# Softmax normalisation moved from one VectorE product to four ScalarE activations, with new job orders on five engines

## The chip, the cores and the metric

The kernel runs on the 8 cores of one Trainium2 chip. The sequence of 2048 tokens is cut into 8 pieces of 256, one for each core; the cores do not speak to each other. The metric is the device time in microseconds of the slowest core; the median of the runs stands for a kernel.

## The reference

One layer of a hybrid decoder trunk, all in float32, D = 1024, sequence 2048:

```
h = x @ w_in                            # 1024 x 2304, split in u_pool, g_pool, q, k, v, g_attn
y_pool = (pool_w . (trailing mean of u over 2, 4, 8, 16 tokens - u)) * pool_scale * silu(g_pool)
scores = q k^T / 8 + T5 bias            # 8 heads, 2 KV heads, window 128, blocks of 128 queries
probs  = softmax([scores, sink])        # a learned sink per head, dropped after the softmax
y_attn = (probs v) * silu(g_attn)
out    = layer_norm(2^0.25 * x + [y_pool, y_attn] @ w_out)
```

What matters here is the softmax: exp(score - maximum), the sum over keys and sink, and the product of each of the 128 x 128 exponentials of a head with one over its query's sum.

## The kernel before, in words

**Numbers.** Each float32 operand of a matmul is split in a high part (rounded to the format that TensorE takes) and a low part (the rest), and each product is three matmuls. The high part is a copy by ScalarE, the low part a subtraction by VectorE or GpSimd. For weights these are the jobs `split`.

**Weights.** They come in 26 pieces of 128 x 1024: 18 tiles of the input projection (`TILES`, line 48: k, q0, q1, v, u3, a0, a1, q2, q3, u2, u1, u0, a2, a3, p3, p2, p1, p0; u for the pooled values, a and p for the two gates) and 8 of the output projection. The first four come with the input ("head"), in eight steps over the contraction. The others, 4 to 25, are loaded by SyncE's queue (`load_w`, line 362) into a ring of four stages: load i waits until the low part of i - 4 has been made. The split parts lie in a ring of six, so ScalarE's `split(i)` (line 628) waits for TensorE's tile i - 6. Which engine makes a low part: GpSimd for 5 to 8, 11 to 13, 15 to 17, VectorE for the others, before and after the change.

**Tiles.** `tile(name, half)` (line 458) is half of the contraction of one tile, 12 matmuls. The result lies in one of four PSUM banks and is taken out by ScalarE and VectorE (`take`). A tile's bank is free when the one four places before it in `ITEMS` (line 59) has been taken out.

**Attention.** There are four units n = 0 to 3 (`UNITS`, line 70): two blocks of queries by two groups of four heads; units 0 and 1 need q0 and q1, units 2 and 3 q2 and q3. For each unit TensorE makes two scores jobs (line 489), VectorE adds scale and bias (`bias`, `add`), folds the window's two ends (`merge`, line 832) and takes the maximum (`max`, line 846); ScalarE makes four exponentials with their sums (`exp`, line 681); VectorE makes the reciprocal of the four sums (`total`, line 852) and multiplies (`norm`, line 859); TensorE transposes (line 505), ScalarE copies the high part (`high`), VectorE makes the low part (`low`) and the parts of the band's corner (`rest_high`, `rest_low`), GpSimd the band (`band_high`, `band_low`); TensorE multiplies by the values (`weigh`, line 516), ScalarE and VectorE add two halves (`copy`, `sum`), VectorE applies the gate (`gate`), and ScalarE and GpSimd split the result (`mix`). There is one buffer `probs` for all units: exponential n + 1 waits for transpose n. The values' copies `v_rest`, needed by the first `weigh`, are ScalarE's job `double`.

**Pooling.** GpSimd makes the window sums (`window`), VectorE subtracts the token (`pooled`), ScalarE and GpSimd split, TensorE applies the map (`linear`), VectorE gates (`gated`), ScalarE and GpSimd split again. `maps` splits the four maps; it needs the table, a load of constants. The position bias goes through memory: a row is made on TensorE, stored (`row`) and read back shifted (`bias`).

**Order.** Each engine runs its jobs in the order that is written out for it, lines 85 to 122; every wait is a semaphore, so an engine that waits holds up all jobs behind it. SyncE's loads go in `SYNC_ORDER`, and a load that waits holds up the later ones. After the jobs TensorE runs five parts of the output projection, VectorE the residual, statistics and layer norm.

Of the kernel before, what the change touches and what calls it, by code (L numbers as in the profile page):

```python
# [15 lines left out]
ALU = mybir.AluOpType  # L16
ACT = mybir.ActivationFunctionType
# [3 lines left out]
P = 128  # L21
# [13 lines left out]
GQ = HEADS // KV  # L35
# [47 lines left out]


SYNC_ORDER = jobs("""
    weights.4 weights.5 weights.6 row table weights.7 bias weights.8 weights.9 weights.10
    weights.11 weights.12 weights.13 weights.14 weights.15 weights.16 resid weights.17
    weights.18 weights.19 weights.20 weights.21 weights.22 weights.23 weights.24 weights.25 norm
""")
TENSOR_ORDER = jobs("""  # L90
    tile.u3.0 tile.u3.1 tile.a0.0 scores.0.0 values tile.a0.1 scores.0.1 tile.a1.0 tile.a1.1
    tile.q2.0 tile.q2.1 scores.1.0 tile.q3.0 tile.q3.1 scores.1.1 transpose.0 tile.u2.0
    tile.u2.1 tile.u1.0 scores.2.0 tile.u1.1 tile.u0.0 transpose.1 scores.2.1 tile.u0.1 weigh.0
    tile.a2.0 tile.a2.1 scores.3.0 tile.a3.0 tile.a3.1 transpose.2 scores.3.1 tile.p3.0
    tile.p3.1 weigh.1 tile.p2.0 linear.3 linear.2 tile.p2.1 tile.p1.0 transpose.3 tile.p1.1
    weigh.2 tile.p0.0 linear.1 tile.p0.1 linear.0 weigh.3
""")
SCALAR_ORDER = jobs("""
    split.4 split.5 take.k split.6 take.q0 take.q1 take.v split.7 take.u3 values split.8 take.a0
    split.9 split.10 exp.0 split.11 take.a1 take.q2 split.12 high.0 take.q3 split.13 split.14  # L100
    exp.1 take.u2 double maps pooled.3 high.1 split.15 split.16 take.u1 copy.0 exp.2 pooled.2
    take.a2 split.17 tail split.18 take.a3 high.2 take.u0 split.19 take.p3 mix.0 copy.1 exp.3
    pooled.1 gated.3 take.p2 high.3 take.p1 mix.1 pooled.0 gated.2 copy.2 split.20 gated.1
    take.p0 split.21 mix.2 copy.3 gated.0 split.22 split.23 mix.3 split.24 split.25
""")
VECTOR_ORDER = jobs("""
    split.4 take.k take.q0 take.q1 constants bias.0.0 add.0.0 values bias.0.1 add.0.1 take.a0
    merge.0 max.0 split.9 split.10 bias.1.0 total.0 add.1.0 norm.0 take.q2 bias.1.1 pooled.3
    add.1.1 take.a1 merge.1 low.0 max.1 take.q3 rest_high.0 rest_low.0 total.1 bias.2.0 norm.1
    add.2.0 split.14 bias.2.1 add.2.1 low.1 merge.2 pooled.2 max.2 rest_high.1 maps rest_low.1  # L110
    total.2 bias.3.0 norm.2 add.3.0 take.a2 sum.0 bias.3.1 gate.0 add.3.1 pooled.1 merge.3
    split.18 max.3 take.a3 take.p3 low.2 gated.3 rest_high.2 total.3 pooled.0 norm.3 sum.1
    rest_low.2 take.p2 gate.1 gated.2 low.3 rest_high.3 rest_low.3 take.p1 sum.2 gated.1
    split.19 take.p0 gate.2 gated.0 split.20 split.21 tail sum.3 gate.3 split.22 split.23
    split.24 split.25
""")
GPSIMD_ORDER = jobs("""
    split.5 split.6 split.7 split.8 window.3 split.11 split.12 band_low.0 split.13 band_high.0
    window.2 split.15 band_low.1 band_high.1 pooled.3 window.1 split.16 pooled.2 window.0
    band_high.2 mix.0 band_low.2 gated.3 split.17 pooled.1 band_high.3 gated.2 pooled.0  # L120
    band_low.3 mix.1 gated.1 mix.2 gated.0 mix.3
""")


# [27 lines left out]
def hybrid_layer(nc, head, weights, x_rows, table, bias_consts, ln_g, ln_b,  # L152
                 scratch, out):
    ctx = ExitStack()
    with ctx:
        def sb(name, shape, dt=F32):
            return ctx.enter_context(nc.sbuf_tensor(name, shape, dt))

        def sem(name):
            return ctx.enter_context(nc.semaphore(name))  # L160
# [27 lines left out]
        bias = sb("bias", [P, HEADS // 2, SPAN])  # L188
# [21 lines left out]
        scores = sb("scores", [P, KV, GQ, SPAN + 1])  # L210
        probs = sb("probs", [P, GQ, P + 1])
# [10 lines left out]
        inv_total = sb("inv_total", [P, GQ])  # L222
# [77 lines left out]
        inv_ready = sem("inv_ready")  # L300
        probs_ready = sem("probs_ready")
# [309 lines left out]
        def _(act):  # L611
            copy = lambda o, i: nc.scalar.activation(o, i, ACT.Copy)  # L612
# [68 lines left out]
            def exp(n):  # L681
# [53 lines left out]
            def maps():  # L735
                act.wait_ge(tables_loaded, 16)
                copy(pool_w_hi[:, :], pool_w_sb).then_inc(pool_w_high, 1)

            run = {"split": split, "take": take, "values": values, "double": double, "exp": exp, "high": high, "copy": copy_low, "mix": mix,
                   "pooled": pooled_part, "gated": gated, "maps": maps, "tail": tail}  # L740
            for name, args in SCALAR_ORDER:
                run[name](*args)
# [7 lines left out]
        def _(dve):  # L750
            tt_ = nc.vector.tensor_tensor
# [100 lines left out]
            def total(n):  # L852
# [2 lines left out]

                    dve.wait_ge(probs_ready, n)
                nc.vector.reciprocal(inv_total[:, :], exp_sum[:, :]).then_inc(inv_ready, 1)

            def norm(n):
                dve.wait_ge(inv_ready, n + 1)  # L860
                tt_(out=probs[:, :, 0:P], in0=probs[:, :, 0:P],  # L861
                    in1=inv_total[:, :].unsqueeze(2).broadcast_to([P, GQ, P]), op=ALU.mult).then_inc(probs_ready, 1)

            def low(n):
                dve.wait_ge(t_high, n + 1)
# [125 lines left out]
            def maps():  # L991
# [192 lines left out]
```

## Time and profile before

| | |
|---|---|
| median of 3 runs | 119.54 us (119.3 to 122.23) |
| profiled execution | 119.52 us |
| its span on the slowest core (core 3) | 117.6 us |
| spans of the 8 cores | 115.9 to 117.6 us |
| busy: TensorE, VectorE, ScalarE, GpSimd | 98.4, 93.9, 61.5, 61.1 us |
| read and written in device memory | 18.15 MB, 1.06 MB |

The span runs from the first to the last instruction on the slowest core; the execution's time has some 1.9 us around it. Busy time counts an instruction from its start to its end, and on TensorE, VectorE and ScalarE the next one starts before the last has ended, so a row of short ones takes less than the sum of their durations. PE stands for TensorE, DVE for VectorE, ACT for ScalarE, POOL for GpSimd, SPq for the queue of loads, and L861 for line 861. An idle time is put down to the instruction that ended it.

### The profile page before, as it was taken

How to read it: one execution, taken by the hardware profiler on the slowest of the kernel's cores; microseconds unless marked ns; L12 is line 12 of the kernel's file. 1: busy time of each engine (PE TensorE's matmuls, PEld its weight loads, DVE VectorE, ACT ScalarE, POOL GpSimd, SP SyncE). 2: the span in 40 equal slices, each digit the busy share in tenths (PEclk: the TensorE clock that was granted, in tenths of full speed). 3: DMA queues.
4: the chain of work that ended last, by engine and by line, in shares of the span. 5: the costliest groups of instructions: out<-in, count | busy, mean ns of one | idle time of the engine just before them, and what ended most of it. 6: DMA issues, size and time to landing. Idle time of an engine off the chain costs nothing. (4 is left out here: it accounts for less than half of the span.)

```text
span 117.6 us, 1812 instructions; the slowest of 8 cores (115.9 to 117.6 us)
## 1 busy us (share of the span) xinstructions
PE 98.4 (84%) x641; PEld 89.7 (76%) x641; DVE 93.9 (80%) x146; ACT 61.5 (52%) x127; POOL 61.1 (52%) x56
## 2 busy tenths in 40 slices
PE   4896999999699949996995399958996999999800
PEld 3584799999699839995994299948974778789700
DVE  0513787476799999999999999699999996919791
ACT  4306786599585839795729554713858353000010
POOL 3110000447779994898899815792987440003150
PEclk9999999999999985999999959999999999999995
DMA  3999999738974686596550040002704688000034
GB/s 71 188 266 306 340 315 315 261 122 167 304 291 113 181 238 217 153 334 223 181 177 7 22 156 0 0 6 75 284 0 178 180 210 312 17 0 0 21 157 178
DMA packets 6228, 19.32 MB, mean 164 GB/s; under 512 B 675, under 2 KB 1740, under 8 KB 6092
## 3 DMA queue, kind: packets, MB, share of 16 engines
q1 hardware_dynamic: 6220, 19.21, 52.7%
q8 instruction: 5, 0.08, 0.3%
q14 instruction: 3, 0.02, 0.1%
HBM read 18.15 MB, written 1.06 MB: 163 GB/s over the span
## 5 line engine op out<-in xcount | busy, mean ns | idle before, releaser
L432 PE MATMUL acc<-x_lo,w_hi 128*128 128x256 f32 (+5 forms) x136 | 39.7, 296 | 0.3 <-DVE w_lo L771 0.3
L432 PE MATMUL acc<-x_hi,w_hi 128*128 128x256 f32 (+5 forms) x136 | 38.7, 303 | 1.1 <-ACT w_hi L612 0.7
L432 PE MATMUL acc<-x_hi,w_lo 128*128 128x256 f32 (+5 forms) x136 | 39.5, 295 | 0.0
L1040 POOL TENSOR_TENSOR w_lo<-w_stage,w_hi 128x1024 fp32r<-128x1024 f32 x10 | 25.0, 2501 | 20.3 <-ACT w_hi L612 20.3
L432 PEld LDWEIGHTS acc<-x_hi,w_hi 128*128 128x128 f32 x136 | 27.3, 203 | 2.6 <-ACT x_hi L612 1.1
L432 PEld LDWEIGHTS acc<-x_lo,w_hi 128*128 128x128 f32 x136 | 27.0, 199 | 0.7 <-DVE w_lo L771 0.6
L432 PEld LDWEIGHTS acc<-x_hi,w_lo 128*128 128x128 f32 x136 | 27.1, 199 | 0.0
L612 ACT ACTIVATE w_hi<-w_stage 128x1024 fp32r<-128x1024 f32 x22 | 23.0, 1054 | 6.4 <-DMA w_stage<-weights 5.0
L776 DVE TENSOR_TENSOR w_lo<-w_stage,w_hi 128x1024 fp32r<-128x1024 f32 x12 | 16.9, 1433 | 1.5 <-ACT w_hi L612 1.5
L552 PE MATMUL acc<-w_hi,mix_hi 128*128 128x512 f32 (+1 forms) x32 | 11.8, 370 | 1.0 <-POOL mix_lo L1099 0.9
L553 PE MATMUL acc<-w_lo,mix_hi 128*128 128x512 f32 (+1 forms) x32 | 11.7, 365 | 0.0
L554 PE MATMUL acc<-w_hi,mix_lo 128*128 128x512 f32 (+1 forms) x32 | 11.7, 365 | 0.0
L1105 POOL TENSOR_TENSOR rstd<-var_eps,minus_half 128x1 f32<-128x1 f32 x2 | 2.4, 1178 | 15.0 <-DVE var_eps L964 15.0
L513 PE MATMUL t_ps<-table_sb,probs 128*128 128x128 f32 x16 | 3.0, 315 | 7.3 <-DVE probs L861 7.3
L689 ACT ACTIVATE probs<-scores,neg_max 128x129 f32<-128x129 f32 x16 | 6.2, 392 | 5.0 <-DVE neg_max L849 5.0
L770 DVE TENSOR_TENSOR x_lo<-head_stage,x_hi 128x384 fp32r<-128x384 f32 x7 | 3.9, 559 | 6.1 <-ACT w_hi L612 6.1
L612 ACT ACTIVATE x_hi<-head_stage 128x384 fp32r<-128x384 f32 x8 | 4.2, 523 | 8.5 <-DMA head_stage<-head 8.4
L552 PEld LDWEIGHTS acc<-w_hi,mix_hi 128*128 128x128 f32 x32 | 6.0, 187 | 2.8 <-DVE w_lo L776 1.3
L513 PEld LDWEIGHTS t_ps<-table_sb,probs 128*128 128x128 f32 x16 | 1.9, 151 | 8.2 <-DVE probs L861 8.2
L861 DVE TENSOR_TENSOR probs<-probs,inv_total 128x512 f32<-128x512 f32 x4 | 8.0, 2009 | 0.0
L747 ACT ACTIVATE head_stage<-head_stage,rstd 128x352 f32<-128x352 f32 x1 | 0.6, 588 | 14.0 <-POOL rstd L1105 14.0
L612 ACT ACTIVATE pt_hi<-t_ps 128x512 fp32r<-128x512 f32 x4 | 2.4, 600 | 8.8 <-PE t_ps L513 4.5
(117 smaller groups left out, 208.1 us busy)
## 6 DMA issues: line engine op xcount, KB each, us to landing
w_stage<-weights SPq DMA_DIRECT2D x22, 512.0 KB, 5.7
head_stage<-head SPq DMA_DIRECT2D x7, 448.0 KB, 10.2
head_stage<-x_rows SPq DMA_DIRECT2D x1, 1024.0 KB, 9.4
head_stage<-ln_g SPq DMA_DIRECT2D x1, 512.0 KB, 7.1
head_stage<-ln_b SPq DMA_DIRECT2D x1, 512.0 KB, 8.0
out<-head_stage SPq DMA_DIRECT2D x1, 512.0 KB, 2.6
table_sb<-table SPq DMA_DIRECT2D x1, 390.5 KB, 10.1
bias<-scratch SPq DMA_DIRECT2D x2, 192.0 KB, 4.7
```

What stands on the lines that cost most here:

```text
L432: return mm(to, w[:, i % RING, k * P:(k + 1) * P], x[:, k, first:], start=start, stop=stop)
L513: last = nc.tensor.transpose(t_ps[:, h, :], probs[:, h, 0:P], ident)
L552: mm(to, mix_hi[:, k, rows], w_hi[:, i % RING, cols], start=first, stop=False)
L553: mm(to, mix_hi[:, k, rows], w_lo[:, i % RING, cols], start=False, stop=False)
L554: last = mm(to, mix_lo[:, k, rows], w_hi[:, i % RING, cols], start=False, stop=final)
L612: copy = lambda o, i: nc.scalar.activation(o, i, ACT.Copy)
L689: last = nc.scalar.activation(probs[:, h, :], scores[:, g, h, SUB:], ACT.Exp, bias=neg_max[:, h:h + 1], accum_out=exp_sum[:, h:h + 1])
L770: tt_(out=x_lo[:, k, :], in0=head_stage[:, k, 0:XT], in1=x_hi[:, k, :].bitcast(F32), op=ALU.subtract)
L776: tt_(out=w_lo[:, i % RING, :], in0=w_stage[:, (i - HT) % STAGES, :], in1=w_hi[:, i % RING, :].bitcast(F32), op=ALU.subtract).then_inc(w_s ...
L861: tt_(out=probs[:, :, 0:P], in0=probs[:, :, 0:P], in1=inv_total[:, :].unsqueeze(2).broadcast_to([P, GQ, P]), op=ALU.mult).then_inc(probs_r ...
L1040: tt_(out=w_lo[:, i % RING, :], in0=w_stage[:, (i - HT) % STAGES, :], in1=w_hi[:, i % RING, :].bitcast(F32), op=ALU.subtract).then_inc(w_s ...
L1105: tt_(out=rstd[:, b:b + 1], in0=var_eps[:, b:b + 1], in1=minus_half[:, :], op=ALU.pow).then_inc(rstd_ready, 1)
```

## The change

The job `norm` goes from VectorE to ScalarE. It was one multiplication of 128 x 512 numbers with the four reciprocals broadcast; it becomes four activations of 128 x 128, each with its head's column of reciprocals as the scale. Its waits are the same, and so are its result, its place in memory and the semaphore that it raises. The five orders of jobs are all rewritten. No job is added or dropped, and no low part goes to another engine.

```diff
 SYNC_ORDER
-    weights.4 weights.5 weights.6 row table weights.7 bias weights.8 weights.9 weights.10
-    weights.11 weights.12 weights.13 weights.14 weights.15 weights.16 resid weights.17
-    weights.18 weights.19 weights.20 weights.21 weights.22 weights.23 weights.24 weights.25 norm
+    weights.4 weights.5 table weights.6 row weights.7 weights.8 bias weights.9 weights.10
+    weights.11 weights.12 weights.13 weights.15 weights.14 weights.16 weights.17 resid
+    weights.18 weights.19 weights.21 weights.20 weights.22 norm weights.24 weights.23 weights.25
 TENSOR_ORDER
-    tile.u3.0 tile.u3.1 tile.a0.0 scores.0.0 values tile.a0.1 scores.0.1 tile.a1.0 tile.a1.1
-    tile.q2.0 tile.q2.1 scores.1.0 tile.q3.0 tile.q3.1 scores.1.1 transpose.0 tile.u2.0
-    tile.u2.1 tile.u1.0 scores.2.0 tile.u1.1 tile.u0.0 transpose.1 scores.2.1 tile.u0.1 weigh.0
-    tile.a2.0 tile.a2.1 scores.3.0 tile.a3.0 tile.a3.1 transpose.2 scores.3.1 tile.p3.0
-    tile.p3.1 weigh.1 tile.p2.0 linear.3 linear.2 tile.p2.1 tile.p1.0 transpose.3 tile.p1.1
-    weigh.2 tile.p0.0 linear.1 tile.p0.1 linear.0 weigh.3
+    tile.u3.0 tile.u3.1 tile.a1.0 values scores.0.0 tile.a0.0 scores.0.1 tile.a0.1 tile.a1.1
+    scores.1.0 tile.q3.0 tile.q2.0 tile.q2.1 tile.q3.1 scores.1.1 transpose.0 tile.u2.0
+    tile.u2.1 tile.u1.0 tile.u0.0 scores.2.0 tile.a2.0 tile.u1.1 scores.2.1 weigh.0 tile.u0.1
+    transpose.1 tile.a3.0 tile.a2.1 scores.3.0 tile.a3.1 tile.p3.0 scores.3.1 transpose.2
+    weigh.1 tile.p3.1 tile.p2.0 tile.p2.1 linear.3 tile.p1.0 tile.p1.1 transpose.3 linear.2
+    weigh.2 tile.p0.0 linear.1 linear.0 tile.p0.1 weigh.3
 SCALAR_ORDER
-    split.4 split.5 take.k split.6 take.q0 take.q1 take.v split.7 take.u3 values split.8 take.a0
-    split.9 split.10 exp.0 split.11 take.a1 take.q2 split.12 high.0 take.q3 split.13 split.14
-    exp.1 take.u2 double maps pooled.3 high.1 split.15 split.16 take.u1 copy.0 exp.2 pooled.2
-    take.a2 split.17 tail split.18 take.a3 high.2 take.u0 split.19 take.p3 mix.0 copy.1 exp.3
-    pooled.1 gated.3 take.p2 high.3 take.p1 mix.1 pooled.0 gated.2 copy.2 split.20 gated.1
-    take.p0 split.21 mix.2 copy.3 gated.0 split.22 split.23 mix.3 split.24 split.25
+    split.4 split.5 maps split.6 take.q0 split.7 take.k take.v take.q1 split.8 values take.u3
+    split.9 split.10 split.11 take.a0 exp.0 split.12 norm.0 take.a1 take.q2 high.0 split.13
+    take.q3 pooled.3 take.u2 split.14 exp.1 split.15 double split.16 norm.1 copy.0 pooled.2
+    high.1 take.u1 exp.2 take.u0 take.a2 split.17 mix.0 norm.2 take.a3 pooled.1 high.2 copy.1
+    split.18 take.p3 exp.3 take.p2 norm.3 pooled.0 gated.3 split.19 take.p1 high.3 mix.1 copy.2
+    gated.2 split.20 split.21 tail gated.1 take.p0 split.22 mix.2 copy.3 gated.0 mix.3 split.23
+    split.24 split.25
 VECTOR_ORDER
...
+    split.4 constants maps take.q0 take.k take.q1 bias.0.0 add.0.0 bias.0.1 add.0.1 merge.0
+    max.0 split.9 take.a0 values total.0 bias.1.0 split.10 add.1.0 take.a1 bias.1.1 add.1.1
+    pooled.3 merge.1 max.1 low.0 take.q2 take.q3 rest_high.0 rest_low.0 bias.2.0 split.14
+    add.2.0 pooled.2 total.1 bias.2.1 add.2.1 merge.2 max.2 sum.0 low.1 rest_high.1 gate.0
+    bias.3.0 total.2 add.3.0 pooled.1 take.a2 rest_low.1 bias.3.1 add.3.1 low.2 take.a3 merge.3
+    max.3 take.p3 rest_high.2 split.18 total.3 pooled.0 gated.3 sum.1 rest_low.2 take.p2 gate.1
+    take.p1 gated.2 low.3 rest_high.3 sum.2 rest_low.3 gated.1 split.19 take.p0 gate.2 split.20
+    gated.0 split.21 tail split.22 sum.3 gate.3 split.23 split.24 split.25
 GPSIMD_ORDER
...
+    split.5 split.6 split.7 split.8 window.3 split.11 split.12 band_high.0 split.13 window.2
+    band_low.0 split.15 pooled.3 split.16 window.1 band_high.1 band_low.1 split.17 band_low.2
+    window.0 mix.0 pooled.2 band_high.2 gated.3 pooled.1 pooled.0 mix.1 band_high.3 gated.2
+    band_low.3 gated.1 mix.2 gated.0 mix.3
...
+            def norm(n):
+                act.wait_ge(inv_ready, n + 1)
+                for h in range(GQ):
+                    last = nc.scalar.activation(probs[:, h, 0:P], probs[:, h, 0:P], ACT.Copy, scale=inv_total[:, h:h + 1])
+                last.then_inc(probs_ready, 1)
...
-            def norm(n):
-                dve.wait_ge(inv_ready, n + 1)
-                tt_(out=probs[:, :, 0:P], in0=probs[:, :, 0:P],
-                    in1=inv_total[:, :].unsqueeze(2).broadcast_to([P, GQ, P]), op=ALU.mult).then_inc(probs_ready, 1)
```

## Rows read from the trace of the kernel before

**Rows 1.** The page's list of busy time, share of the span and instructions.

```profile
PE 98.4 (84%) x641; PEld 89.7 (76%) x641; DVE 93.9 (80%) x146; ACT 61.5 (52%) x127; POOL 61.1 (52%) x56
```

**Rows 2.** Busy time by stretch, all engines: length, busy (instructions), clock, DMA.

```profile
28.20:91.10 62.90, 53.02 (x386) 50.35 (x384) 59.80 (x90) 40.25 (x93) 48.98 (x42) 0.95 0.47 151
91.10:111.30 20.20, 20.14 (x110) 16.86 (x110) 15.89 (x24) 3.62 (x5) 4.23 (x3) 1.00 0.35 105
```

**Rows 3.** Waits of TensorE: us in total, times, longest.

```profile
PE t_ps L513 <- DVE probs L861: 7.3, 4, 3.3
PE s_ps L502 <- DVE scores L830: 1.6, 2, 0.9
PE acc L552 <- POOL mix_lo L1099: 0.9, 1, 0.9
```

**Rows 4.** Busy time by stretch, TensorE alone: length, busy, granted clock, DMA share, GB/s.

```profile
31.80:37.54 5.74, 5.74 (x49) 1.00 0.60 198
44.00:49.71 5.71, 5.71 (x38) 0.74 0.56 177
67.93:72.08 4.15, 4.15 (x26) 0.65 0.24 98
```

**Rows 5.** The page's costliest groups: count, busy us, mean ns, idle before.

```profile
L612 ACT ACTIVATE w_hi<-w_stage 128x1024 fp32r<-128x1024 f32 x22 | 23.0, 1054 | 6.4 <-DMA w_stage<-weights 5.0
L689 ACT ACTIVATE probs<-scores,neg_max 128x129 f32<-128x129 f32 x16 | 6.2, 392 | 5.0 <-DVE neg_max L849 5.0
L861 DVE TENSOR_TENSOR probs<-probs,inv_total 128x512 f32<-128x512 f32 x4 | 8.0, 2009 | 0.0
```

**Rows 6.** Timeline of VectorE, two products: start us, duration us.

```profile
52.96 1.01 DVE L861 TENSOR_TENSOR probs<-probs,inv_total 128x512 f32<-128x512 f32 x1
76.83 2.85 DVE L861 TENSOR_TENSOR probs<-probs,inv_total 128x512 f32<-128x512 f32 x1
```

**Rows 7.** Timeline of GpSimd, four of its ten low parts of weights.

```profile
26.23 2.40 POOL L1040 TENSOR_TENSOR w_lo<-w_stage,w_hi 128x1024 fp32r<-128x1024 f32 x1 [1.56 <-ACT w_hi L612]
40.37 5.14 POOL L1040 TENSOR_TENSOR w_lo<-w_stage,w_hi 128x1024 fp32r<-128x1024 f32 x2
76.58 2.54 POOL L1040 TENSOR_TENSOR w_lo<-w_stage,w_hi 128x1024 fp32r<-128x1024 f32 x1
```

**Rows 8.** Groups of ScalarE by form, its one copy of 128x128.

```profile
L612 ACT ACTIVATE ident_r<-table_sb 128x128 fp32r<-128x128 f32 x1 | 0.3, 299 | 0.0
```

**Rows 9.** DMA issues from 6.6 to 9 us: count, KB each, us to landing.

```profile
w_stage<-weights SPq DMA_DIRECT2D x3, 512.0 KB, 13.6
```

**Rows 10.** Timeline of the queue of loads, the bias.

```profile
23.70 1.30 SPq L386 DMA_DIRECT2D bias<-scratch  x2
```

**Rows 11.** Timeline of ScalarE: tile k, the second unit's exponential, the doubling.

```profile
23.07 1.99 ACT L612 ACTIVATE k<-acc 64x384 fp32r<-64x384 f32 x4 [0.88 <-PE acc L432]
48.16 0.41 ACT L689 ACTIVATE probs<-scores,neg_max 128x129 f32<-128x129 f32 x1 [0.64 <-DVE neg_max L849]
50.13 2.36 ACT L612 ACTIVATE v_rest<-v 64x1024 fp32r<-64x1024 f32 x3
```

**Rows 12.** Timeline of TensorE: the first scores and three of the transposes.

```profile
28.16 0.52 PE L502 MATMUL s_ps<-k,q 128*128 128x384 f32 x2
43.34 1.00 PE L513 MATMUL t_ps<-table_sb,probs 128*128 128x128 f32 x4 [1.21 <-DVE probs L861]
54.03 0.44 PE L513 MATMUL t_ps<-table_sb,probs 128*128 128x128 f32 x2 [0.95 <-DVE probs L861]
66.71 0.55 PE L513 MATMUL t_ps<-table_sb,probs 128*128 128x128 f32 x3 [3.32 <-DVE probs L861]
```

**Rows 13.** Timeline of VectorE: the first bias and the third unit's maximum.

```profile
30.07 0.56 DVE L824 SCALAR_TENSOR_TENSOR scores<-s_ps,bias 128x384 f32<-128x384 f32 x1 [1.06 <-DMA bias<-scratch]
60.35 0.68 DVE L849 TENSOR_REDUCE neg_max<-scores 128x4 f32<-128x516 f32 x1
```

More of the change, by code:

```diff
@@ L106 @@
 VECTOR_ORDER = jobs("""
[L107 to L112, printed above, removed]
@@ L113 @@
-    rest_low.2 take.p2 gate.1 gated.2 low.3 rest_high.3 rest_low.3 take.p1 sum.2 gated.1
-    split.19 take.p0 gate.2 gated.0 split.20 split.21 tail sum.3 gate.3 split.22 split.23
-    split.24 split.25
+    split.4 constants maps take.q0 take.k take.q1 bias.0.0 add.0.0 bias.0.1 add.0.1 merge.0
+    max.0 split.9 take.a0 values total.0 bias.1.0 split.10 add.1.0 take.a1 bias.1.1 add.1.1
+    pooled.3 merge.1 max.1 low.0 take.q2 take.q3 rest_high.0 rest_low.0 bias.2.0 split.14
+    add.2.0 pooled.2 total.1 bias.2.1 add.2.1 merge.2 max.2 sum.0 low.1 rest_high.1 gate.0
@@ L116 @@
+    bias.3.0 total.2 add.3.0 pooled.1 take.a2 rest_low.1 bias.3.1 add.3.1 low.2 take.a3 merge.3
+    max.3 take.p3 rest_high.2 split.18 total.3 pooled.0 gated.3 sum.1 rest_low.2 take.p2 gate.1
+    take.p1 gated.2 low.3 rest_high.3 sum.2 rest_low.3 gated.1 split.19 take.p0 gate.2 split.20
+    gated.0 split.21 tail split.22 sum.3 gate.3 split.23 split.24 split.25
 """)
 GPSIMD_ORDER = jobs("""
-    split.5 split.6 split.7 split.8 window.3 split.11 split.12 band_low.0 split.13 band_high.0
-    window.2 split.15 band_low.1 band_high.1 pooled.3 window.1 split.16 pooled.2 window.0
@@ L120 @@
-    band_high.2 mix.0 band_low.2 gated.3 split.17 pooled.1 band_high.3 gated.2 pooled.0
-    band_low.3 mix.1 gated.1 mix.2 gated.0 mix.3
+    split.5 split.6 split.7 split.8 window.3 split.11 split.12 band_high.0 split.13 window.2
+    band_low.0 split.15 pooled.3 split.16 window.1 band_high.1 band_low.1 split.17 band_low.2
+    window.0 mix.0 pooled.2 band_high.2 gated.3 pooled.1 pooled.0 mix.1 band_high.3 gated.2
+    band_low.3 gated.1 mix.2 gated.0 mix.3
 """)
@@ L737, in maps @@
                 copy(pool_w_hi[:, :], pool_w_sb).then_inc(pool_w_high, 1)
-            run = {"split": split, "take": take, "values": values, "double": double, "exp": exp, "high": high, "copy": copy_low, "mix": mix,
+            run = {"split": split, "take": take, "values": values, "double": double, "exp": exp, "norm": norm, "high": high, "copy": copy_low, "mix": mix,
                    "pooled": pooled_part, "gated": gated, "maps": maps, "tail": tail}
@@ L996, in _ @@
             run = {"split": split, "take": take, "values": values, "bias": biased_low, "add": biased_scores, "merge": merge, "max": maximum,
-                   "total": total, "norm": norm, "low": low, "rest_high": rest_high, "rest_low": rest_low, "sum": sum_parts, "gate": gate,
+                   "total": total, "low": low, "rest_high": rest_high, "rest_low": rest_low, "sum": sum_parts, "gate": gate,
                    "pooled": pooled_part, "gated": gated, "maps": maps, "tail": tail, "constants": constants}
```

## The prediction

> **What bounds the kernel now.** I read the busy list first [rows 1]: TensorE is busy 84% of the 117.6 us span and VectorE 80%. Averages decide nothing, so I then read the busy time by stretch [rows 2]. From 28.2 to 91.1 us, where the softmax lies between projection tiles, VectorE works 59.80 of 62.9 us: it is the full engine there, while TensorE works 53.02 ScalarE 40.25, GpSimd 48.98. From 91.1 to 111.3 TensorE runs the output projection without a hole; the last 6.3 us of the span is layer norm and store. The third view is what TensorE waited for [rows 3]: 7.3 us at its four transposes of the probabilities, for the product that the change removes, 1.6 us for biased scores, 0.9 us for a low part of the mixture. Together 9.8 us. The fourth is the granted clock. At full clock 48 tile matmuls fill 5.74 us, 0.12 us each; in two stretches behind a wait the clock is 0.74 and 0.65 and 36 and 24 matmuls take 5.71 and 4.15 us [rows 4], where 4.3 and 2.9 were due. That is 1.4 + 1.3 = 2.7 us at the lower of two levels. So TensorE loses 9.8 + 2.7 = 12.5 us between 28 and 91 us, and that is all that a better order can win.
>
> **Removed.** Four VectorE products, 8.0 us of the full engine's time [rows 5], the shortest 1.01 and the longest 2.85 us [rows 6]. What they take above four times 1.01, 4.0 us, falls where GpSimd works on operands in memory: the last starts at 76.83, and GpSimd's subtraction of weights runs from 76.58 to 79.12 [rows 7]. The Trainium skill, "SBUF — State Buffer", section "Who interferes with whom", has it that a VectorE instruction with both inputs in SBUF and a GpSimd instruction that reads SBUF shut each other out, the first to issue going first; the trace agrees with 2.85 against 1.01 us. Whether those 4.0 us leave with the product or pass on to the next such instruction is the first rival.
>
> **Added.** Sixteen ScalarE activations of 128x128 with a factor read from a column. The trace has no such row. Below, a plain copy of 128x128 takes 0.299 us [rows 8]; above, the exponential of 128x129, which reads its bias from a column, 0.392 us [rows 5]. Four in a row cost 1.2 to 1.6 us; I take 1.3, being nearer the exponential but without its accumulator reads. ScalarE gains 4 x 1.3 = 5.2 us of work on 40.25 in 62.9 us and does not become full. On the chain from exponential to transpose 1.3 replaces 1.0 to 2.85, but now behind whatever ScalarE has queued.
>
> **Moved: the start.** Nothing changes up to about 20 us. The load of the table (390.5 KB) now goes ahead of weights 6. Bounds for that: nothing, if it finds gaps, and 2 us, if it goes at the 200 GB/s of a usual stretch [rows 4]; the rings are full there (three loads of weights issued from 6.6 us on take 13.6 us to land [rows 9]), at some 300 GB/s, so I take 1.3 us. Weights 6 landed at about 23.7 (the bias load, freed by the stored row behind it, is issued at 23.70 [rows 10]) and now land at 25.0. ScalarE splits them until 26.0 (1.05 us each [rows 5]), GpSimd until 28.4 (2.40 us [rows 7]). TensorE now wants tile a1 ahead of a0 when u3 ends at 26.7: a new wait of 1.6 us. ScalarE takes tile k at 23.07 today [rows 11]; now split 6 (to 26.0), q0 (two copies of 256 columns, 0.8 beside 0.30 for 128 [rows 8]) and split 7 (0.95 back to back) stand ahead of it, then 1.99 us for k: 29.7, and VectorE's last subtractions 30.6. The first scores, 28.16 us today [rows 12], start at 30.6 instead, TensorE having waited 0.9 us more. The stored row is 1.3 us later too, so the bias, for which VectorE starts at 30.07 today [rows 13], is there at 31.4: 0.4 us at the second scores. Start: 2.9 us of waits against 0.9 before. Bounds: 0.9, if weights 6 come as now, and 4.5, if the load of weights 8, which is moved ahead of the bias load, holds the bias by its 1.7 us.
>
> **Moved: the middle.** I carry each queue forward with the rows' durations. VectorE gets maximum 0 done at about 36.8, ScalarE stands at the load of weights 11 and does exponential 0 at 37.7 to 39.3, split 12, and norm 0 until 41.6. TensorE has a0, a1, q2, q3 and three scores behind it at 42.4: no wait, where today transpose 0 starts at 43.34 after 1.2 us of waiting [rows 12]. Next, the load of weights 14 is moved behind that of 15, which GpSimd's split 11 frees at 41.3 (split 8 until 34.0, window 3 4.9, the split 2.4); by two loads at once it lands at 47.6, ScalarE's split 14 is over at 48.6, exponential 1 at 50.2 (it starts at 48.16 today [rows 11], so nothing is won here). Behind it stand split 15 (0.95), the doubling of values (2.36 [rows 11]) and split 16 (0.95), then norm 1: 55.8. TensorE waits 0.5 at scores 2.1, 0.6 for the doubled values at weigh 0, which the new order has earlier, 0.2 at transpose 1. But this transpose comes 32 matmuls (4.0 us) later in the order than today's at 54.03 [rows 12], so TensorE is 2.1 us ahead at 55.9. With no product to do VectorE gives maximum 2 at 56.8 (61.03 today [rows 13]); exponential 2 ends at 59.0, norm 2 at 62.4, when TensorE arrives at 63.0. That removes the 3.32 us in front of 66.71 [rows 12]. Norm 3 ends at 70.3, TensorE is there at 71.9: transpose 3 waits for nothing either. Middle: 1.3 us of waits.
>
> **Moved: the end.** Gate 2 stands behind split 19 on VectorE, mix 2 behind split 22 on ScalarE, mix 3 behind tail and split 22 on VectorE. TensorE, now earlier, waits 0.5 for mix 2, 0.1 for the last gated part and 1.0 for mix 3: 1.6 us, against 0.9. The norm loads go ahead of weights 24, long before these are needed. From the last matmul on nothing changes: 6.3 us.
>
> **Sum.** Waits 2.9 + 1.3 + 1.6 = 5.8 instead of 9.8: 4.0 us won. Clock: the wait of 3.3 us goes, but the start has 2.5 us of waits close together, about as many as stood ahead of the stretch at 44 us. I take one slow stretch instead of two, 1.3 us won; ends: none of it (the same 2.7 us) and all of it. 119.52 - 4.0 - 1.3 = **114.2 us**. The profiled run's own time is 119.52 for a span of 117.6, the median of the three runs 119.54.
>
> **Rivals.** First, the port waits pass on. GpSimd, beside which the long products ran, keeps its 48.98 us of work in the middle [rows 2]; if VectorE's next two-input instruction takes over the waiting, it saves 4 x 1.01 = 4.0 of 8.0 us, half of the 7.3 us at the transposes, 3.7, while the start (2.0) and the end (0.7) cost as above: 1.0 us won, **118.5 us**. This is also where the page's rule named above leads, as the lock follows the instructions in time and not the product. Against it: scores and maxima read PSUM or one operand, and two of the four products are followed by such. Chance 0.22.
>
> Second, slower: ScalarE's queue becomes the late one at a single place. The load of weights 14, issued at about 41.7 behind 15, stands ahead of exponential 1 (through split 14), and norm 1 ends 8.2 us after it lands. If it takes the 13.6 us of the loads queued together at the start [rows 9] instead of 5.9, it lands at 55.3, and TensorE's transpose 1 is 7.7 us later: 114.2 + 7.7 = **121.9 us**. The forecast's gain is gone once it lands after 52.9. For it: ScalarE waits 5.0 us for weights today [rows 5] and GpSimd, which frees these loads, did splits 11 and 12 only at 40.37 to 45.51 [rows 7]. Against: later loads of the same size come in about 6 us. Chance 0.13.
>
> **Numbers.** Forecast case 0.65, its own range 110.5 (all but the new start's cost and 0.6 us of other waits won: 12.5 - 2.9 - 0.6 = 9.0) to 117.1. The range takes in the first rival and 1 us above it, 110.5 to 119.5; the slower case and a little of the rest stay out. Two per cent is 2.4 us, about what a measurement can tell. Faster 0.65, within 2% 0.22, slower 0.13.
>
> **What would show it.** Right: VectorE's busy time down by about 8 us, ScalarE's up by 5; a wait of 1 to 2 us of TensorE for GpSimd's low weights near 27 us; none over 1 us at transposes 2 and 3; last matmul at about 106. Wrong in the first step: VectorE still over 56 us busy in the stretch, two-input instructions longer. Wrong in the middle: TensorE waiting over 2 us at transpose 1, behind ScalarE's norm 1 at the load of weights 14. Everything rests on waits that move little as the engines' orders change together; one late load would make it wrong.

## The result, and the profile after

The changed kernel runs in 114.53 us (median of 4, 113.69 to 115.38) against 120.02; the ratio is 0.9546, with a 95% interval of 0.9486 to 0.9606. A second set on another occasion gave 114.11 us and 0.9564 (0.9527 to 0.9602). So the change takes 4.5% or some 5.4 us. The profiled execution took 114.15 us for a span of 112.1 us.

The page's list of busy time, to be read beside [rows 1]:

```profile
PE 97.9 (87%) x641; PEld 88.7 (79%) x641; DVE 87.2 (78%) x142; ACT 66.1 (59%) x143; POOL 58.7 (52%) x56
```

VectorE gave off 6.7 us (93.9 to 87.2) though the four products alone were 8.0 us [rows 5]; ScalarE took on 4.6 (61.5 to 66.1). Busy time by stretch, all engines, the columns as in [rows 2]; the second stretch ends with the last matmul:

```profile
28.20:91.10 62.90, 57.39 (x417) 52.81 (x416) 57.63 (x92) 45.97 (x112) 47.97 (x42) 1.00 0.58 170
91.10:105.25 14.15, 14.15 (x87) 12.36 (x85) 11.19 (x18) 2.96 (x3) 1.53 (x1) 1.00 0.03 10
```

TensorE did 417 matmuls in the first stretch where it had done 386, at a granted clock of 1.00 throughout, where it had 0.95. The last matmul is over at 105.3 us, not 111.3. What it waited for, to be read beside [rows 3]:

```profile
PE v_ps L531 <- DVE rest L881: 1.5, 1, 1.5
PE t_ps L416 <- POOL q L1029: 1.5, 1, 1.5
PE s_ps L502 <- DVE scores L836: 1.4, 2, 1.2
PE v_ps L531 <- POOL band_lo L1087: 1.3, 1, 1.3
PE t_ps L486 <- ACT v_t L612: 0.4, 1, 0.4
PE acc L432 <- ACT x_hi L612: 0.4, 1, 0.4
PE v_ps L531 <- ACT v_rest L612: 0.3, 1, 0.3
PE s_ps L502 <- DVE k L794: 0.2, 1, 0.2
```

Without the two of the first ten microseconds (L416 and x_hi) that is 5.1 us against 9.8. Of the 7.3 us at the transposes nothing is left on this core; six of the seven others wait there once, for 0.2 to 0.7 us. The transposes themselves, on the timeline of TensorE, beside [rows 12]:

```profile
42.32 0.60 PE L513 MATMUL t_ps<-table_sb,probs 128*128 128x128 f32 x4
...
56.58 0.66 PE L513 MATMUL t_ps<-table_sb,probs 128*128 128x128 f32 x4
...
64.18 0.66 PE L513 MATMUL t_ps<-table_sb,probs 128*128 128x128 f32 x4
...
74.72 0.49 PE L513 MATMUL t_ps<-table_sb,probs 128*128 128x128 f32 x3
```

None has a wait in brackets. The new instructions are one group of the page:

```profile
L696 ACT ACTIVATE probs<-probs,inv_total 128x128 f32<-128x128 f32 x16 | 5.1, 392 | 2.0 <-DVE inv_total L863 1.8
```

Sixteen starts and ends fill 5.1 us, four in a row 1.28 us.

A ratio is taken over those executions alone in which neither die ran longer than the other at a lower clock and which lie within 1.5% of the fastest, so it can differ from the quotient of two medians; of e5 and e7 below only one execution in six is such, and their medians of all six stand without a ratio.

### The profile page after: what moved, and what is told of

Its sections match the earlier page's. It is cut to its first block, busy times and chain, and to the rows that moved or that the text cites. A ratio compares the mean times of both kernels' runs of the same rounds, so it can differ in the third digit from the quotient of the medians.

```text
span 112.1 us, 1824 instructions; the slowest of 8 cores (109.8 to 112.1 us)
## 1 busy us (share of the span) xinstructions
PE 97.9 (87%) x641; PEld 88.7 (79%) x641; DVE 87.2 (78%) x142; ACT 66.1 (59%) x143; POOL 58.7 (52%) x56
## 4 chain that ended last, share of the span: by engine, by line
PE 32%; DVE 28%; DMA 19%; issue 7%; ACT 6%; POOL 5%; SPq 0%; DVEq 0%; ACTq 0%
DMA w_stage<-weights 16%; PE acc L552 6%; PE acc L554 6%; PE acc L553 6%; PE acc L432 5%; DVE head_stage L918 4%; DVE w_lo L782 3%; DMA head_stage<-head 3%; DVE scores L830 3%; PE t_ps L598 3%; DVE scores L846 2%; DVE k L794 2%; POOL mix_lo L1077 2%; DVE rest L881 2%; DVE scores L836 2%
## 5 line engine op out<-in xcount | busy, mean ns | idle before, releaser
L432 PE MATMUL acc<-x_lo,w_hi 128*128 128x256 f32 (+5 forms) x136 | 38.8, 289 | 0.0
L432 PE MATMUL acc<-x_hi,w_hi 128*128 128x256 f32 (+5 forms) x136 | 37.6, 295 | 0.4 <-ACT x_hi L612 0.4
L432 PEld LDWEIGHTS acc<-x_hi,w_hi 128*128 128x128 f32 x136 | 25.8, 192 | 2.1 <-ACT x_hi L612 1.1
L432 PEld LDWEIGHTS acc<-x_hi,w_lo 128*128 128x128 f32 x136 | 26.2, 193 | 0.0
L432 PEld LDWEIGHTS acc<-x_lo,w_hi 128*128 128x128 f32 x136 | 26.2, 193 | 0.0
L782 DVE TENSOR_TENSOR w_lo<-w_stage,w_hi 128x1024 fp32r<-128x1024 f32 x12 | 15.6, 1318 | 3.4 <-ACT w_hi L612 3.2
L554 PEld LDWEIGHTS acc<-w_hi,mix_lo 128*128 128x128 f32 x32 | 6.0, 188 | 1.1
L553 PEld LDWEIGHTS acc<-w_lo,mix_hi 128*128 128x128 f32 x32 | 6.0, 188 | 1.0
L696 ACT ACTIVATE probs<-probs,inv_total 128x128 f32<-128x128 f32 x16 | 5.1, 392 | 2.0 <-DVE inv_total L863 1.8
L830 DVE SCALAR_TENSOR_TENSOR scores<-s_ps,bias 128x384 f32<-128x384 f32 x8 | 4.4, 549 | 2.3 <-PE s_ps L502 1.2
```

Of the source, the lines that this page charges most:

```text
L432: return mm(to, w[:, i % RING, k * P:(k + 1) * P], x[:, k, first:], start=start, stop=stop)
L553: mm(to, mix_hi[:, k, rows], w_lo[:, i % RING, cols], start=False, stop=False)
L554: last = mm(to, mix_lo[:, k, rows], w_hi[:, i % RING, cols], start=False, stop=final)
L696: last = nc.scalar.activation(probs[:, h, 0:P], probs[:, h, 0:P], ACT.Copy, scale=inv_total[:, h:h + 1])
L782: tt_(out=w_lo[:, i % RING, :], in0=w_stage[:, (i - HT) % STAGES, :], in1=w_hi[:, i % RING, :].bitcast(F32), op=ALU.subtract).then_inc(w_s ...
L830: stt(out=scores[:, g, 2 * t:2 * t + 2, 0:SPAN], in0=s_ps[:, :, SPAN:2 * SPAN], scalar=SCALE, in1=pair_bias, op0=ALU.mult, op1=ALU.add).th ...
```

## The experiments

### What part of the gain is the move, and what the orders

**The move alone (e1).** The orders of before, the job put in at four places on ScalarE:

```diff
 SCALAR_ORDER (of before)
-    take.a1 take.q2 split.12   ...  double maps       ...  tail split.18         ...  gated.3 take.p2
+    take.a1 take.q2 norm.0 split.12 ... double norm.1 maps ... tail norm.2 split.18 ... gated.3 norm.3 take.p2
 VECTOR_ORDER (of before)
-    norm.0 ... norm.1 ... norm.2 ... norm.3
```

> The normalisation alone is moved to ScalarE; all five orders stay those of the kernel before, with norm 0 to 3 put behind take q2, double, tail and gated 3 on ScalarE. Theory A (VectorE is the full engine of the middle and the whole product leaves it): VectorE's busy time falls by 6.5 to 8 us, the 7.3 us of waits at the transposes fall to 2 to 4, time 115 to 117.5 us; the rest of the gain is the orders'. Rival B (the port waits pass on): VectorE's busy time falls by about 4 us and its other two-input instructions get longer by about 4 us in sum, time 117.5 to 119. Rival C (the orders do it all, the move only makes them possible): 119 to 121.

Measured: 115.44 us, ratio 0.9639 (0.9545 to 0.9733). **The orders alone (e2)**, the product back on VectorE:

```diff
 VECTOR_ORDER (of after)
-    bias.1.0 split.10 ... bias.2.1 add.2.1 ... total.2 add.3.0 ... total.3 pooled.0
+    bias.1.0 norm.0 split.10 ... bias.2.1 norm.1 add.2.1 ... total.2 norm.2 add.3.0 ... total.3 norm.3 pooled.0
```

> The new five orders with the product back on VectorE, norm 0 to 3 behind bias 1.0, bias 2.1, total 2 and total 3. Theory A: VectorE is full again, 8 us of product lie in the way of maxima and biases; the wait at the transposes comes back in part: 118 to 121 us. Rival C (the orders alone bring the gain): 114 to 116.5 us.

Measured: 121.91 us, ratio 1.0104 (1.0045 to 1.0162). So the orders alone cost 1%, the move alone wins 3.6%, both together 4.5%. Rival C falls. What the orders add to the move (0.9639 to 0.9546, or to the 0.9564 of e12 below) is within the intervals; that they win anything is not shown by the times. The time of e1 lies in the range of its theory A, but two of that theory's signs missed: VectorE's busy time fell by 5.5 us, not by 6.5 to 8, and the waits at the transposes came to 5.6 us, not 2 to 4. In e2 TensorE's longest waits are for biased scores, behind VectorE's products:

```profile
PE s_ps L502 <- DVE scores L830: 6.5, 2, 3.8
```

In e1 TensorE still waits at two of the transposes, and now for ScalarE:

```profile
PE t_ps L513 <- ACT probs L696: 5.6, 2, 2.8
```

At transpose 1 it is the doubling of the values (2.35 us) and exponential 1 that stand in front of norm 1 on ScalarE. The new orders put other tiles ahead of the transposes, and in the changed kernel at most 0.7 us of this wait is left on any core.

### What was it that left VectorE

The prediction's first rival said that the 4.0 us which the products took above their own time are waits for GpSimd and stay on VectorE. Two kernels take the arithmetic away and leave the instruction. In **e8** the product of before is cut to one column of each head, both inputs still in memory:

```diff
-                tt_(out=probs[:, :, 0:P], in0=probs[:, :, 0:P],
-                    in1=inv_total[:, :].unsqueeze(2).broadcast_to([P, GQ, P]), op=ALU.mult).then_inc(probs_ready, 1)
+                tt_(out=probs[:, :, 0:1], in0=probs[:, :, 0:1],
+                    in1=inv_total[:, :].unsqueeze(2).broadcast_to([P, GQ, 1]), op=ALU.mult).then_inc(probs_ready, 1)
```

> The kernel before with its orders, the product cut to one column of each head, so the normalisation is left out; nothing is added to ScalarE. With the run that moved the normalisation alone (115.4 us against 119.5) it tells what ScalarE's activations cost there. Theory A (they cost little beyond their own latency at the two transposes that wait 2.8 us each): 113.5 to 115. Rival B (ScalarE's queue is what those two waits come from): 112.5 or below. VectorE's busy time tells how much of the 8.0 us leaves and how much other instructions take over: 88 to 89 if as much as with the move alone, 86 if all leaves.

Measured: 116.91 us, ratio 0.9788 (0.9726 to 0.9851): leaving out the arithmetic wins less than moving the whole job (0.9639 in e1). VectorE's busy time is 91.4 us, where 86 to 89 was expected. Both theories of the expectation miss, since both took the waiting to belong to the work. The four tiny products on VectorE's timeline:

```profile
39.90 1.46 DVE L861 TENSOR_TENSOR probs<-probs,inv_total 128x4 f32<-128x4 f32 x1
51.66 0.49 DVE L861 TENSOR_TENSOR probs<-probs,inv_total 128x4 f32<-128x4 f32 x1
62.63 1.67 DVE L861 TENSOR_TENSOR probs<-probs,inv_total 128x4 f32<-128x4 f32 x1
74.44 2.33 DVE L861 TENSOR_TENSOR probs<-probs,inv_total 128x4 f32<-128x4 f32 x1
```

Four numbers for each partition take up to 2.33 us. The last one starts at 74.44 and ends at 76.77; GpSimd's timeline has, in the same kernel:

```profile
74.20 2.54 POOL L1040 TENSOR_TENSOR w_lo<-w_stage,w_hi 128x1024 fp32r<-128x1024 f32 x1
```

which ends at 76.74. The other three products end at 41.36, 52.15 and 64.30, and instructions of GpSimd end at 41.34, 52.13 and 64.28: each product is over 0.02 to 0.03 us behind one. In **e11** the same place holds an instruction with one input:

```diff
+                nc.vector.tensor_reduce(out=probs[:, :, 0], in_=probs[:, :, 0:1], op=ALU.max, axis=AX.X).then_inc(probs_ready, 1)
```

> The kernel before with the product replaced by a reduction over one column of each head (one input, 128x4), so the normalisation is left out. With the product cut to 128x4 but with its two inputs in memory, the four instructions still took 1.46, 0.49, 1.67 and 2.33 us. Theory A (a VectorE instruction with two inputs in memory waits for GpSimd's whole instruction, one with a single input does not): four times 0.15 to 0.2 us, and the instructions with two inputs behind them get longer in part; 114.5 to 116.5. Rival B (whatever VectorE does on this buffer waits): durations as with two inputs, 116.5 to 117.5.

Measured: 113.32 us, ratio 0.9476 (0.9426 to 0.9525), and the four take 149 to 152 ns each:

```profile
L861 DVE TENSOR_REDUCE probs<-probs x4: 149/151/152, 40.8 to 72.2; 128x4 f32<-128x4 f32 x4
```

Rival B falls; the time is below the range of theory A (114.5 to 116.5), whose durations came. One input instead of two is worth 3.1% of the kernel (0.9788 to 0.9476), more than the arithmetic (1.0 to 0.9788). The instruction of e11 is also another operation, but that is not the reason: in the kernel before the same operation with one of its inputs in PSUM,

```profile
56.55 0.68 DVE L870 TENSOR_TENSOR pt_lo<-t_ps,pt_hi 128x512 fp32r<-128x512 f32 x1
```

ran its 0.68 us inside a low part of GpSimd's that lasted from 56.34 to 58.76. What passes on to others is in the sums of durations by kind of instruction. With the move alone (e1) the products' 8.0 us are gone and VectorE's busy time falls from 93.9 to 88.4, by 5.5; the other 2.5 us turn up elsewhere, most in the two merges of scores with both inputs in memory and in `rest` of the low part:

```profile
L850 DVE TENSOR_TENSOR scores<-scores 128x256 f32<-128x256 f32 x2 | 2.4, 1200 | 0.0
L881 DVE TENSOR_TENSOR rest<-pt_lo,table_sb 64x512 fp32r<-64x512 f32 x4 | 4.9, 1214 | 0.1
```

where before they took 0.83 and 3.52 us. So 2.5 us passed on, where the first rival has 4.0.

How much of the 8.0 us was waiting can be worked out better than in the prediction, which took the shortest product, 1.01 us, as free of it. In the kernel before, GpSimd and then VectorE have these rows:

```profile
52.81 0.62 POOL L1061 TENSOR_TENSOR win_b<-win_a 128x261 f32<-128x261 f32 x1
```

```profile
80.47 0.69 DVE L880 TENSOR_TENSOR rest<-pt_lo,table_sb 64x512 fp32r<-64x512 f32 x1
```

The product of 1.01 us started at 52.96 [rows 6], behind the first of them, and that one ended at 53.43. The second has as many numbers per partition as a product and both inputs in memory, and ran while GpSimd was idle. At 0.69 us each the four products are 2.8 us of work and 5.2 us of waiting (an estimate). The four tiny products of e8, 5.95 us where one input takes 0.6, agree: 5.3 us of waiting. So about half of the waiting left with the job and half passed on.

### What the activations cost in the new orders

**e3** leaves the product out of the changed kernel; the job, its place and its waits stay:

```diff
-                for h in range(GQ):
-                    last = nc.scalar.activation(probs[:, h, 0:P], probs[:, h, 0:P], ACT.Copy, scale=inv_total[:, h:h + 1])
+                last = nc.scalar.activation(probs[:, 0, 0:1], probs[:, 0, 0:1], ACT.Copy, scale=inv_total[:, 0:1])
```

> The changed kernel, with the product left out: instead of four activations of 128x128 one of a single column, so that the order and the waits stay. It measures what ScalarE's 4 x 1.28 us still cost. Theory A (ScalarE has room, its norm is on time or hidden but at transpose 1 and 3): 0.5 to 1.5 us less than the changed kernel, 113 to 114. Rival D (ScalarE's queue is the new bound of the middle): over 3 us less, 111.5 or below.

Measured: 115.15 us, ratio 0.9604 (0.9508 to 0.9700), no faster than the changed kernel. In the new orders ScalarE's 5 us are covered, and rival D falls; nor did the 0.5 to 1.5 us of theory A come. In the old orders the nearest step, from e11 to e1, is 1.6% (0.9476 to 0.9639), but it also takes the job from VectorE's place to ScalarE's. On all eight cores of e3 TensorE waits 1.9 us for `rest` at weigh 1, where it was 1.5 to 1.6, and 0.9 to 1.4 us at one scores job, where on seven cores of the changed kernel the longest is 0.3 to 0.4: VectorE comes next in line. On the profiled core the clock behind it is lower. One thing stands against a closer reading: at 28 us, ahead of the first of these activations, e3's cores wait 1.0 to 3.0 us for the low weights and those of the changed kernel none to 2.1, which the edit does not explain. The two intervals together leave room for a gain of some 0.7 us (0.9604 against 0.9546). TensorE's waits, and its row of 67.3 to 74.0 us with its busy time, clock, share and GB/s of the DMA engines:

```profile
PE v_ps L531 <- DVE rest L880: 1.9, 1, 1.9
```

```profile
67.30:74.00 6.70, 6.70 (x38) 0.60 0.42 157
```

### The start

**e4** keeps everything but the order of loads, which is that of before (table behind weights 6 and the row, weights 8 behind the bias, 14 ahead of 15).

> The changed kernel with the order of loads of the kernel before (table behind weights 6, the bias ahead of weights 8, weights 14 ahead of 15, norm loads last). Prediction's start: the table ahead of weights 6 costs 1.3 us there, so undoing it would win up to 1 us, while weights 8 come some 3 us later and weights 14 some 1.5 us earlier, which lets exponential 1 start sooner: 113.5 to 115. Rival E (the order of loads matters, since tile q3 now comes ahead of q2 and needs weights 8 early): slower than the changed kernel by 1 to 3 us.

Measured: 114.58 us, ratio 0.9561 (0.9478 to 0.9645), the same as the changed kernel. The order of loads does nothing to the time by itself, and rival E falls; nor is the wait at tile a1 cured, which is 1.0 to 2.5 us on all eight cores. On ScalarE's timeline of e4 one sees why the table's place does not matter:

```profile
24.52 0.63 ACT L612 ACTIVATE pool_w_hi<-table_sb 128x512 fp32r<-128x512 f32 x1 [3.01 <-DMA table_sb<-table]
25.06 1.05 ACT L612 ACTIVATE w_hi<-w_stage 128x1024 fp32r<-128x1024 f32 x1
```

The job `maps` now stands ahead of split 6 and waits for the table; with the table loaded later, split 6 is held by `maps` instead of by its own weights. **e5** therefore moved both:

```diff
 SYNC_ORDER
-    weights.5 table weights.6 row
+    weights.5 weights.6 table row
 SCALAR_ORDER:  maps from behind split.5 to behind take.u3
 VECTOR_ORDER:  maps from behind constants to behind split.9
```

> The changed kernel with its start mended: the table is loaded behind weights 6, and the job maps goes on ScalarE from behind split 5 to behind take u3 and on VectorE to behind split 9. In the changed kernel six of eight cores show TensorE waiting 0.4 to 2.1 us at tile a1 for GpSimd's low part of weights 6, and the old order of loads did not cure it, since ScalarE then stood at the table ahead of split 6. Theory A (ScalarE waits in maps for the table, ahead of split 6): the wait falls below 0.7 us on all cores and the time by 0.5 to 1.3 us, to 113.2 to 114. Rival B (split 6 is held by tile k, or what is won at the start is waited for later): same time within 0.4 us.

Measured: median 116.94 us (113.47 to 117.70); no ratio. The wait for weights 6 is at most 1.0 us on the profiled cores where it had been 2.1, and two other cores wait 0.9 and 1.1 us at the same tile for VectorE's copy of q. But single cores are up to 4 us longer. VectorE's split 10, which `maps` has put 0.6 us further behind split 9, is lost to GpSimd's splits 11 and 12 on two of the eight cores, and they are the two longest. On the slowest core, VectorE and then GpSimd:

```profile
42.22 3.45 DVE L782 TENSOR_TENSOR w_lo<-w_stage,w_hi 128x1024 fp32r<-128x1024 f32 x1
```

```profile
39.40 5.19 POOL L1041 TENSOR_TENSOR w_lo<-w_stage,w_hi 128x1024 fp32r<-128x1024 f32 x2
```

In the changed kernel the same split starts at 39.98 and takes 1.30 us; on the six other cores of e5 it takes 1.22. The lost 2.2 us end as a wait of 2.66 us at scores 1.1. Theory A had the wait below 0.7 us on all cores, which two cores missed; one execution in six, 113.47 us, had its time.

### The middle

**e6** puts two jobs of VectorE ahead of the one that held them:

```diff
 VECTOR_ORDER
-    bias.2.0 split.14 add.2.0 ...  add.3.0 pooled.1 take.a2 rest_low.1
+    bias.2.0 add.2.0 split.14 ...  add.3.0 rest_low.1 pooled.1 take.a2
```

> The changed kernel with two jobs of VectorE put ahead: rest_low 1 ahead of pooled 1 (whose two inputs in memory took 1.95 us beside GpSimd's split 17) and add 2.0 ahead of split 14. In the changed kernel TensorE waits 1.5 us at weigh 1 for the first and 1.2 us at scores 2.1 for the second on some cores, 0.3 on others. Theory A: the wait at weigh 1 falls to under 0.5 us, time 0.7 to 2 us less. Rival B (the next thing is as late: average of the halves, the band or the low part on GpSimd): under 0.4 us less.

Measured: 114.41 us, ratio 0.9580 (0.9531 to 0.9630), no gain. The wait at weigh 1 fell to 0.4 us, as theory A had it, but all eight cores now wait 1.2 to 1.9 us at transpose 1. **e7** is e5 and e6 in one:

> Both mends together. Theory A: they add up, 1.2 to 3 us less than the changed kernel, 111.5 to 113.3. Rival B: TensorE, earlier at the start, waits as much longer in the middle for ScalarE's norm 1 or for the load of weights 14: 113.5 to 114.5.

Measured: median 116.45 us (114.41 to 118.34), with e5's fault on two cores, where split 10 takes 3.45 us. **e10** went further:

```diff
 VECTOR_ORDER
-    bias.2.0 split.14 add.2.0 pooled.2 total.1 ...  add.3.0 pooled.1 take.a2 rest_low.1
+    bias.2.0 add.2.0 total.1 split.14 pooled.2 ...  add.3.0 rest_low.1 pooled.1 take.a2
 SCALAR_ORDER
-    double split.16 norm.1
+    double norm.1 split.16
 GPSIMD_ORDER
-    gated.2 band_low.3
+    band_low.3 gated.2
```

> The same mends of the middle without the start's: the changed kernel with rest_low 1 ahead of pooled 1, add 2.0 and total 1 ahead of split 14, norm 1 ahead of split 16, band_low 3 ahead of gated 2. The run with only the first two of these won at weigh 1 and lost 1.2 to 1.9 us at transpose 1, behind ScalarE's norm 1. Theory A: the wait at transpose 1 is under 0.5 us now, time 1 to 2 us less than the changed kernel of the same call. Rival B: within 0.5 us of it.

Measured: 116.24 us, ratio 0.9728 (0.9672 to 0.9784), **2 us slower** than the changed kernel, e12 below, and the intervals are apart. **e9** adds the start, with `maps` behind take u2 on ScalarE and behind rest_low 0 on VectorE:

> The start's mend without its fault: in the first try maps stood ahead of split 10 on VectorE, which came 0.6 us later, met GpSimd's split 12 and took 3.45 us instead of 1.2 to 1.3 on some cores. Now the table is loaded behind weights 6, and maps goes where both engines are idle today (ScalarE behind take u2, VectorE behind rest_low 0). With it: rest_low 1 ahead of pooled 1, add 2.0 and total 1 ahead of split 14, norm 1 ahead of split 16, band_low 3 ahead of gated 2 on GpSimd. Theory A (the waits left are single jobs standing in the way): 111.5 to 113.2 us. Rival B (VectorE and GpSimd meet elsewhere, and a wait moved is a wait found again): 113.8 to 115.5.

Measured: 116.36 us, ratio 0.9724 (0.9680 to 0.9769). The changed kernel again, **e12**:

> The changed kernel again, unaltered, on this call's chip, so that the mends are compared with it directly: 113.7 to 115.4 us as before, ratio to the kernel before 0.950 to 0.960.

Measured: 114.11 us, 0.9564 (0.9527 to 0.9602), as expected. Theory A falls for all four mends (e6, e7, e9, e10). They have one thing in common: split 14 comes second on all their cores. VectorE's split 14 in e10 and GpSimd's split 15 beside it:

```profile
51.61 3.21 DVE L782 TENSOR_TENSOR w_lo<-w_stage,w_hi 128x1024 fp32r<-128x1024 f32 x1
```

```profile
51.39 2.36 POOL L1041 TENSOR_TENSOR w_lo<-w_stage,w_hi 128x1024 fp32r<-128x1024 f32 x1 [1.55 <-ACT w_hi L612]
```

and the same two in the changed kernel:

```profile
51.39 1.22 DVE L782 TENSOR_TENSOR w_lo<-w_stage,w_hi 128x1024 fp32r<-128x1024 f32 x1
```

```profile
51.85 3.00 POOL L1041 TENSOR_TENSOR w_lo<-w_stage,w_hi 128x1024 fp32r<-128x1024 f32 x1 [1.23 <-ACT w_hi L612]
```

Where VectorE is 0.46 us ahead it takes 1.22 us and GpSimd 3.00; where it is 0.22 us behind it takes 3.21 and GpSimd 2.36. All eight cores of e10 have 2.9 to 3.2 us there, all eight of the changed kernel 1.2 to 1.3. Put behind add 2.0, split 14 lost its turn by a hair and VectorE 2 us. But these 2 us of VectorE's are not e10's loss. In e6 the same split comes second as well, on all eight cores, for 3.0 to 3.3 us,

```profile
51.09 3.32 DVE L782 TENSOR_TENSOR w_lo<-w_stage,w_hi 128x1024 fp32r<-128x1024 f32 x1
```

and e6 is as fast as the changed kernel. What e9 and e10 have and e6 has not is a wait in front of the output projection, in e10 0.7 to 1.0 us on all eight cores, in e9 0.2 to 1.0; TensorE's wait, and VectorE's a little earlier on the same core of e10:

```profile
PE acc L552 <- POOL mix_lo L1100: 1.0, 1, 1.0
```

```profile
81.35 0.48 DVE L931 SCALAR_TENSOR_TENSOR mix_p<-acc,half_scale,gate_p 128x256 f32<-128x256 f32 x1 [0.73 <-POOL mix_lo L1077]
```

`mix_p` is one buffer, and VectorE may fill it again only when GpSimd has made the low part of gated 2, which both kernels put behind band_low 3. That costs VectorE 0.7 us on every core, and what follows is late at the output. The wait of 1.2 to 1.9 us that e6 has at transpose 1 is gone in e10, but seven of its cores wait 1.5 to 2.0 us at the scores of unit 3 instead. The rest of the loss in the profiled execution of e10 is clock: cores 6 and 7, the two longest, have

```profile
74.00:84.00 10.00, 9.79 (x60) 0.81 0.47 156
```

and 0.81 from 72 us to the end, where the six others have 1.00; the same two do so in e9. The two fastest executions of e10, in which no core's mean clock is under 0.95, took 115.46 and 115.53 us, 1.4 us more than the changed kernel. No run puts band_low 3 back alone, so how much of this is its doing is not measured.

## Why the prediction was right or wrong, point by point

**The time.** 114.2 us forecast, 114.53 and 114.11 measured, in the range of 110.5 to 119.5, and faster by over 2% as forecast. That it is within 0.4 us is in part luck, as its terms were off in both directions: the waits of the start by 2.3 us too high, of the middle by 3.2 too low, of the end by 1.6 too high, the clock's gain by 1.4 too low.

**VectorE is the full engine, and its products bind.** Right. The four waits at the transposes, 7.3 us, are gone, and e1 shows that the move alone wins most of the time. But of the signs named for this step one came out against it: VectorE is still 57.6 us busy in the stretch, over the 56 that were to show the step wrong, and its busy time fell by 6.7 us and not about 8. The 2.5 us that passed on are one reason; the other is that the same 62.9 us now hold more of the work, 417 matmuls instead of 386.

**The price on ScalarE.** Right: 1.3 us for four was taken, 1.28 is measured. That it stays covered was right as well (e3).

**The first rival.** It was given 0.22. Its time did not come, but its mechanism did, in part: in e1 2.5 us passed on, where it had 4.0. The rule of the Trainium skill cited with it, "SBUF — State Buffer", section "Who interferes with whom", agrees with these traces in both directions: in e8 each product ends 0.02 to 0.03 us behind an instruction of GpSimd, and in e10 and in the changed kernel whichever split starts second ends late by nearly the rest of the other (3.21 instead of 1.22 us, 3.00 instead of 2.36). The sum used neither 8.0 nor 4.0 us of VectorE's time but the waits of TensorE, and so was not hurt. Two things were wrong: the own time of a product, 1.01 us, had waiting in it (some 0.7 us is left), and the queues were carried forward with durations from the rows of before, for instructions whose duration is set by what GpSimd does at that moment.

**The start.** The wait at tile a1 was forecast at 1.6 us: it is there on six of eight cores, 0.4 to 2.1 us, and not on the profiled one. Its cause was half seen: the load of the table alone does nothing (e4), since `maps` stands at the table anyway. The 0.9 us in front of the first scores became 0.4 + 0.2, at 30.29 where 30.6 was said. The bias was not late: VectorE comes to it at 31.16 from its own queue, without a wait. 2.9 us were forecast, 0.6 measured on the profiled core.

**The middle.** Transposes were forecast at 42.4, 55.9, 63.0 and 71.9 and came at 42.3, 56.6, 64.2 and 74.7. The walk through the queues also ran ahead of the sum: from transpose 3 to the last matmul TensorE needed 30.6 us here, 29.3 without its one wait, so a transpose 3 at 71.9 and 1.6 us of waits behind it would have put the last matmul at 102.8, not at the 106 of the forecast. The sum adds waits alone and did not carry that error. Of the forecast waits, scores 2.1 was 1.24 us instead of 0.5, weigh 0 0.3 instead of 0.6, transpose 1 none instead of 0.2. Two were missed: 1.5 us at weigh 1, where `rest_low 1` stands behind `pooled 1`, which took 1.95 us beside GpSimd's split 17 where 0.41 would do,

```profile
63.24 1.95 DVE L918 SCALAR_TENSOR_TENSOR head_stage<-win_b,u_ext 128x256 f32<-128x256 f32 x1
```

and 1.3 us at weigh 3 for GpSimd's band. Middle: 1.3 us forecast, 4.5 measured. This is the step that failed most.

**The end.** 1.6 us forecast for mix 2, the gated part and mix 3, nothing measured: TensorE was at transpose 3 2.8 us later than forecast, and the parts are there when it comes to the output.

**The clock.** One of the two slow stretches was expected to stay, 1.3 us; on the profiled core none did, 2.7 us. On one other core 0.97 instead of 1.00 is granted over the middle (0.77 and 0.66 from 64 to 70 us), and in e12 on four of the eight, each with one such stretch, where before seven of the eight cores had two. So the one stretch of the forecast comes on some cores and not on others; what decides it is not shown.

**The sum.** 5.8 us of waits forecast, 5.1 measured; 4.0 + 1.3 us won by the forecast, 4.7 + 2.7 by the views, of which the last matmul shows 6.0 (111.3 to 105.3). Most of the 1.4 us between is work: of the 641 matmuls 504 lay behind 28.2 us, and 496 before, and eight at 0.12 us are some 1.0 us (an estimate). The rest is not accounted for. The stretch behind the last matmul is 6.8 us instead of 6.3.

**The second rival** did not come: exponential 1 starts at 49.18, forecast 48.6, and ScalarE stood 1.98 us at the load of weights 14; so its place was the right one, its size was not.

## What to carry to other kernels

An instruction's duration in a trace is not its price: here a product of 128x512 that took 2.0 us was some 0.7 us of work and 1.3 us of waiting for another engine, and about half of the waiting went to other instructions of the same kind, not away. Where two engines shut each other out, ask of each job that is moved which of the two starts first at the new place; 0.2 us decided over 2 us of VectorE's time here, though e6 shows that these need not be the kernel's. A lost turn that stands out on a timeline is no cause until a kernel that has it is slower than one that has not. Four mends that a list of waits suggests were worth nothing or less than nothing. And the work was worth moving to an engine outside the pair, even at a higher price per job: 1.28 us on ScalarE for what is some 0.7 us of work on VectorE.

## What the runs showed of the hardware that was not expected

A VectorE product of four numbers per partition with two inputs in memory takes 0.49 to 2.33 us beside GpSimd, a reduction of the same four numbers 0.15 us, and that difference alone is 3.1% of a kernel of 120 us (0.9788 to 0.9476). The wait does not shrink with the instruction: each of the four ended with the GpSimd instruction beside it. A VectorE subtraction with one of its inputs in PSUM does not wait: 0.68 us for 128x512 beside the same kind of GpSimd instruction. GpSimd loses as VectorE does when it comes second: 3.00 instead of 2.4 us for a subtraction of 128x1024.
